# A bidirectional RWKV-7 layer step: the order of the scan's products on TensorE, and the PSUM bank of the state update

**Profiler page.** One profiled execution on the slowest core, in us unless ns is written; L12 is line 12 of the kernel. 1 busy time (PEld: TensorE's weight loads), 2 busy tenths in 40 slices (PEclk: granted clock), 3 DMA queues, 4 the chain that ended last, 5 costly groups with the idle time before them and its releaser, 6 DMA issues.

```text
span 2865.1 us, 65324 instructions
## 1 busy us (share of the span) xinstructions
PE 2712.8 (95%) x27766; PEld 2543.0 (89%) x27766; DVE 1442.3 (50%) x2754; ACT 823.7 (29%) x1542; POOL 739.7 (26%) x883
## 2 busy tenths in 40 slices
PE   3899999999999979999999989999699999999997
PEld 2799999999999967778888879999699999999996
DVE  1355665655845725776666651542633333333334
ACT  3344243343342413333333330211411111111112
POOL 0311111111211215555555532212122212211221
PEclk8899999999999989999999999999899999999999
DMA  7324425425335254444444552212011111111101
GB/s 297 100 69 138 138 72 177 135 68 176 108 103 153 79 169 122 132 122 140 135 136 142 155 209 97 89 50 81 30 45 45 37 44 44 44 37 44 44 29 66
DMA packets 276308, 293.76 MB, mean 103 GB/s; under 512 B 76128, under 2 KB 215776, under 8 KB 275936
## 3 DMA queue, kind: packets, MB, share of 16 engines
q1 hardware_dynamic: 267104, 254.54, 28.9%
q0 software_dynamic: 7200, 28.84, 2.7%
q10 hardware_dynamic: 1760, 6.82, 0.6%
HBM read 198.76 MB, written 91.36 MB: 101 GB/s over the span
## 4 chain that ended last, share of the span: by engine, by line
PE 92%; issue 3%; DVE 3%; DMA 2%; ACT 1%; SPq 1%; POOL 0%; DVEq 0%; POOLq 0%; ACTq 0%
PE gbank L730 26%; PE inv L730 23%; PE bank L730 23%; PE ser L730 17%; PE inv L916 1%; DMA ring<-in_wblocks 1%; PE bank L903 1%; DVE gmat L1756 1%; DMA xt_d<-xt_s 0%; DVE xr L1588 0%; DVE xb L1993 0%; POOL wsp L693 0%; SPq L543 0%; SPq L544 0%; DVE yf L1816 0%
## 5 line engine op out<-in xcount | busy, mean ns | idle before, releaser
L693 POOL TENSOR_TENSOR wsp<-ring,wsp 128x1024 fp32r<-128x1024 f32 x88 | 215.8, 2453 | 842.2 <-ACT wsp L1464 819.1
L624 POOL TENSOR_TENSOR wsp<-ring,wsp 128x1024 fp32r<-128x1024 f32 x67 | 174.8, 2609 | 746.7 <-ACT wsp L1260 746.7
L730 PE MATMUL gbank<-xn_hi,wsp 128*128 128x384 f32 x1312 | 348.3, 339 | 18.9 <-DVE xn_lo L1950 18.2
L730 PE MATMUL bank<-xn_hi,wsp 128*128 128x384 f32 x1312 | 345.3, 337 | 0.4 <-POOL wsp L693 0.4
L730 PE MATMUL inv<-xn_hi,wsp 128*128 128x384 f32 x1312 | 343.5, 337 | 0.0
L730 PEld LDWEIGHTS gbank<-xn_hi,wsp 128*128 128x128 f32 x1312 | 239.5, 189 | 23.7 <-issue 15.7
L730 PEld LDWEIGHTS bank<-xn_hi,wsp 128*128 128x128 f32 x1312 | 238.3, 188 | 2.5 <-POOL wsp L693 0.7
L730 PEld LDWEIGHTS inv<-xn_hi,wsp 128*128 128x128 f32 x1312 | 237.9, 188 | 1.8 <-POOL wsp L624 1.1
L1464 ACT ACTIVATE wsp<-ring 128x1024 fp32r<-128x1024 f32 x88 | 92.6, 1052 | 465.0 <-PE inv L730 385.5
L730 PE MATMUL ser<-xn_hi,wsp 128*128 128x384 f32 x816 | 218.8, 342 | 5.4 <-DVE xr L1588 5.4
L730 PE MATMUL bank<-xn_lo,wsp 128*128 128x384 f32 x656 | 220.5, 336 | 1.4 <-issue 1.4
(11 more groups left out here) (380 smaller groups left out, 5295.0 us busy)
## 6 DMA issues: line engine op xcount, KB each, us to landing
ring<-in_wblocks SPq DMA_DIRECT2D x195, 512.0 KB, 3.6
ub<-op_d SPq DMA_DIRECT2D x144, 256.0 KB, 2.8
op_d<-ar SPq DMA_DIRECT2D x32, 576.0 KB, 5.4
op_d<-bk SPq DMA_DIRECT2D x32, 576.0 KB, 6.2
vb<-v_d SPq DMA_DIRECT2D x144, 64.0 KB, 3.0
xt_d<-xt_s POOLq DMA_DIRECT2D x8, 576.0 KB, 3.2
x_d<-zero SPq DMA_DIRECT2D x8, 576.0 KB, 6.8
v_d<-vn SPq DMA_DIRECT2D x8, 576.0 KB, 6.8
```

Of the source, the lines that this page charges most:

```text
L624: GT(wsp[s % 2][1][:], ring[(N_ADA_RING + s) % RING][:], wsp[s % 2][0][:].bitcast(F32), ALU.subtract).then_inc(S["wsplit_lo"], 1)
L693: nc.gpsimd.tensor_tensor(wsp[b % 2][1][:], ring[(N_MIX0 + b) % RING][:], wsp[b % 2][0][:].bitcast(F32), ALU.subtract).then_inc(S["wl_ok"], 1)
L730: return nc.tensor.matmul(out, lhsT, rhs, start=start, stop=stop)
```

**Timings so far.**

- time, median of three runs: 2875.52 us (2867.75 to 2883.12)
- profiled execution: its own time, its span: 2867.05 us, 2865.1 us
- TensorE matmul / weight load busy over the span: 2712.8 us (95%) / 2543.0 us (89%)
- VectorE / ScalarE / GpSimd busy over the span: 1442.3 us (50%) / 823.7 us (29%) / 739.7 us (26%)
- the scans: from about 1085 to 1680 us, 72 steps
- 1300 to 1400 us: matmul / weight load / VectorE / ScalarE / GpSimd busy: 99.72 / 81.83 / 70.33 / 38.89 / 53.03 us of 100
- granted TensorE clock there: 1.00

**Computes.**

```python
def step(S, inp):
    r_t, w_t, k_t, v_t, a_t, b_t = inp
    sa = jnp.einsum('bhvk,bhk->bhv', S, a_t)
    S = S * w_t[:, :, None, :] + sa[..., None] * b_t[:, :, None, :] + v_t[..., None] * k_t[:, :, None, :]
    return S, jnp.einsum('bhvk,bhk->bhv', S, r_t)
...
s_final, y = lax.scan(step, s0.astype(jnp.float32), (...), reverse=reverse)
```

**Modification.** ur's product with the gram matrix comes directly behind the transposes and opens the accumulation group, then the spread, and then the state's part of ur, which closes the group; the first gram matrix comes behind them. y's product with the state and the first two pieces of the second gram matrix move from between `left` and `serial_u` to behind `right`. The state update is written to the last quarter of the inverse's second PSUM bank and no longer to that of `ser`'s first bank, and it waits for VectorE's sum (`xt_ok`) and for ScalarE's two copies (`tt_ok`), which read the inverse's banks in this step.

```diff
--- before.py
+++ after.py
@@ -963,23 +963,25 @@
             def ur_state(u):
 
                 (p, j), q = divmod(u, NC), u % LOADS
-                serial_free(u)
                 if j < NC_LAT:
                     pe.wait_ge(S["s_ok"], 2 * (NC_LAT * p + j + 1))
                     for d in range(2):
                         for h in range(2):
                             hs = halves_of[h]
                             for b in halves_of:
-                                mm(ser[b, h, d * HD:(d + 1) * HD], ub[q][hs, d, 0, b], state[d][j % 2][hs, :], d == 0, False)
+                                ins = mm(ser[b, h, d * HD:(d + 1) * HD], ub[q][hs, d, 0, b], state[d][j % 2][hs, :], False, d == 1)
+                    ins.then_inc(S["ur_full"], 1)
 
             def serial_ur(u):
 
                 j, q, g = u % NC, u % LOADS, gmat[u % SETS]
+                serial_free(u)
                 for d in range(2):
                     for h in range(2):
                         for b in halves_of:
-                            ins = mm(ser[b, h, d * HD:(d + 1) * HD], g[:, d, h, 2, b], vb[q][:, d, halves_of[h]], j == NC_LAT and d == 0, d == 1)
-                ins.then_inc(S["ur_full"], 1)
+                            ins = mm(ser[b, h, d * HD:(d + 1) * HD], g[:, d, h, 2, b], vb[q][:, d, halves_of[h]], d == 0, j == NC_LAT and d == 1)
+                if j == NC_LAT:
+                    ins.then_inc(S["ur_full"], 1)
 
             def serial_u(u):
 
@@ -1010,11 +1012,14 @@
                 pe.wait_ge(S["u_ok"], u + 1)
                 pe.wait_ge(S["tok_ok"], u + 1)
                 if j != NC_LAT - 1:
+                    if in_flight(u):
+                        pe.wait_ge(S["xt_ok"], sums(round_of(u) + 1))
+                        pe.wait_ge(S["tt_ok"], u + 2)
                     for d in range(2):
                         for x in range(2):
                             for h in range(2):
                                 hs = halves_of[h]
-                                ins = mm(ser[hs, 0, 3 * P + d * HD:3 * P + (d + 1) * HD], tok[u % TOKS][:, h, 2 * d + x, :],
+                                ins = mm(inv[hs, 1, 3 * P + d * HD:3 * P + (d + 1) * HD], tok[u % TOKS][:, h, 2 * d + x, :],
                                          vb[q][:, d, hs] if x else up[:, h, d, :], x == 0, x == 1)
                     ins.then_inc(S["s_full"], 1)
 
@@ -1097,29 +1102,27 @@
                 if there(s + 1):
                     token_major(s + 1)
                 if serial:
-                    ur_state(s)
-                if ahead:
-                    gram(s + 4, 0, (0, 1, 2))
-                if serial:
                     serial_ur(s)
                     if j == 4:
                         pe.wait_ge(S["ada_ok"], p + 1)
                 for x in finals(s - 1):
                     spread(*x)
+                if serial:
+                    ur_state(s)
+                if ahead:
+                    gram(s + 4, 0, (0, 1, 2))
                 if inverses:
                     left(s)
-                if serial:
-                    y_state(s)
-                if ahead:
-                    gram(s + 4, 1, (0, 1))
                 if serial:
                     serial_u(s)
                     if j == 2:
                         modulation(p)
                 if inverses:
                     right(s)
+                if serial:
+                    y_state(s)
                 if ahead:
-                    gram(s + 4, 1, (2,))
+                    gram(s + 4, 1, (0, 1, 2))
                 for x in finals(s):
                     mean(*x)
                 if serial:
@@ -1800,7 +1803,7 @@
                     dve.wait_ge(S["sf_out"], 32 * p)
                 for d in range(2):
                     c = chunk(d, j)
-                    o = ser[:, 0, 3 * P + d * HD:3 * P + (d + 1) * HD]
+                    o = inv[:, 1, 3 * P + d * HD:3 * P + (d + 1) * HD]
                     if j < NC_LAT:
                         stt(state[d][1 - j % 2][:], o, gstep[:, p, d, c:c + 1], stg[:, d, :], mul, add).then_inc(S["s_ok"], 1)
                     else:
```

**After the run.** The edit cost 0.52% of the run time.

The changed kernel takes 2895.33 us (median of 11 runs, 2885.49 to 2898.07) against 2875.52 us before (11 runs in the same comparison, 2867.75 to 2885.87). The ratio is 1.0052, 95% interval 1.0037 to 1.0066: 11 to 19 us slower. The profiled execution took 2890.75 us, its span is 2888.8 us.

The account below looks back on a forecast made before the run. The prediction took TensorE to bound the scans, with the switch-gap gain eaten by the state update's wait: 50 steps times 0.4 us less 3 us is 17 us, or 2893 us, range 2864 to 2910.

Parts of the forecast that it names:

- some 50 steps: Scans: some 50 of 72 steps each get 0.4 us longer, as the state update waits for ScalarE's copies.
- the eight steps in which a modulation is computed: Scans: these eight steps do not get longer but gain 0.4 us each, taken as 3 us off the total.
- The chain it named: Scan step: first mask 0.66 us later, then scaling, sum and ScalarE's copies, ending 1345.05; the state update waits for them.
- The step of the state update: Scan step: the state update starts at 1345.15 instead of 1344.71, 0.4 us later, with about 0.1 us for the semaphore.
- Four terms: VectorE in a scan step: mask moved 0.66 us to end at 1342.74, scaling 1.26 us, sum 0.42 us, giving 1344.45.
- The gain: TensorE in the scans: the 0.39 us gap and one other switch go, 0.4 to 0.5 us a step if nothing becomes late.
- The way to the other side: Scans: VectorE catches up, the state update hardly waits, switch gaps save 0.3 us in 72 steps: 2854 us; faster given 0.2.

**Why the prediction was right, and where its sizes were off.**

**The main cause.** The changed kernel is 11 to 19 us slower. The slowdown is the state update's new wait for the inverse's sum and ScalarE's two copies. Three numbers show it: with the state update back in its old bank, and the new order kept, the kernel took 1.0002 times the time before (0.9976 to 1.0029); with the bank and the wait alone, in the old order, 1.0129 times; with the bank, the wait and the new order kept, but VectorE scaling the output ahead of the first mask, 1.0002 times. TensorE waits 14.3 us in 46 places for those copies in the changed kernel, 37.7 us in 62 places with the wait alone, and 1.0 us in two with the scaling ahead. The copies end late because VectorE's mask of the first gram matrix starts 0.84 us later than before, and the three operations that scale the output stand between it and the sum: with only these three moved ahead of the mask the copies end at 5.70 us of a step and not at 6.26. ScalarE's copies read the bank that the state update now writes, and the changed kernel makes it wait for them. By the Trainium skill, in "PSUM — Partial Sum Buffer", section "PSUM bank collisions raise a hardware error", two engines at one bank and the same partitions collide even at different columns. By that rule the wait is needed; no run here leaves it out, so the trace bears out only what it costs.

**The direction and the size.** The prediction was 2893 us: some 50 steps that each get 0.4 us longer, less 3 us for the eight steps in which a modulation is computed, 17 us in all. Measured were 2895.33 us, and a ratio of 1.0052, 11 to 19 us. In the two profiles the scans, to the start of the next stage, are 11.7 us longer; what the change adds beyond them, if anything, is not shown. The time is nearer to 2893 than the terms deserve, and that part is luck. The chain it named is the one that the trace shows: first mask late, scaling and sum behind it, then the copies, then the state update.

**The step of the state update was mis-sized.** It was put 0.4 us later than before (0.44 by the terms). It starts at 6.38 us of a step against 6.17, so 0.21 us later. Four terms were off. The mask starts 0.84 us later and not 0.66, because ur's part from the state, which also stands ahead of the first gram matrix as before, now has a gap of its own before it. The scaling takes 1.05 us and not 1.26: the 1.26 us of the step that the prediction read has a longer middle operation in it (0.57 us, where the changed kernel has 0.35). The scaling starts 0.08 us before the record of the mask ends, as it does in the kernel before, which the prediction read and did not take off. And the sum starts 0.09 us before the last scaling operation's record ends, so 0.42 us counts as 0.33. The last 0.03 us are in the adding up: the terms put the sum's end at 1344.42, and the prediction has 1344.45.

**The number of steps held.** The prediction let some 50 steps wait, and TensorE waits for the copies in 46 places, 0.3 us on average. The plain steps (units 0, 1, 3, 4 and 6 of a pair of heads) are 0.23 to 0.28 us longer and not 0.4, that of unit 8 is 0.34 us longer, with a wait of 0.48, and that of unit 5 is 0.2 us longer in its shortest cases and more where irregular gaps stand in it. The step of unit 7, which updates no state, is not longer: over the seven pairs of heads that another pair follows, it takes 7.8 us on average in both kernels. In the first pair of heads the wait shows in two steps only, and its nine steps together are 0.85 us shorter than before.

**The gain was mis-sized.** The prediction held that fewer switches between tile shapes and the lost 0.39 us gap ahead of ur's product would give 0.4 to 0.5 us a step if nothing became late. With nothing late (the state update in its old bank) a plain step takes 7.85 us against 7.94: 0.09 us, and the other kinds of steps gain 0.10 to 0.21 us. The modulation steps, where the wait is covered by the modulation's matmuls, gain 0.16 us instead of 0.4.

Counted from the start of one group of weight loads to that of the next, the account of a plain step is this. The first gram matrix takes 0.33 us less than before (0.71 against 1.04), as the switch behind it and the gap of 0.39 us are gone. But `left`, which follows it, takes 0.32 us more (0.67 against 0.35), `serial_u` 0.07 us more, and y's product with the state and the second gram matrix together 0.16 us less. That leaves 0.1 us. Of the other switches none fell away. The gap of 0.17 us behind the transposes now stands ahead of ur's product and no longer ahead of its part from the state, the one behind the spread now stands ahead of that part and no longer ahead of `left`, and the one ahead of `serial_u` follows `left` and no longer the second gram matrix.

So half of what `left` lost, 0.16 us, is that switch to `serial_u`, which only moved. The other half is a part of the old gap. The last moving operands of a gram matrix are 256 wide, and the reading that fits is that TensorE has streaming left to do behind them, whatever comes next. Before, that showed in the gap; now it shows inside `left`, which follows with the same tile shape. In the kernel before, `left` comes behind the spread:

```profile
1341.55 0.21 PEld L730 LDWEIGHTS inv<-xtb,gmat 64*64 64x64 f32 x8 [0.17 <-issue]
...
1341.66 0.33 PEld L730 LDWEIGHTS inv<-xtb,lm 64*64 64x64 f32 x16
```

In the changed kernel it comes behind the gram matrix:

```profile
1343.89 0.37 PEld L730 LDWEIGHTS inv<-xtb,gmat 64*64 64x64 f32 x8
1344.10 0.29 PE L730 MATMUL inv<-xtb,gmat 64*64 64x64 f32 x8
1344.16 0.33 PEld L730 LDWEIGHTS inv<-xtb,lm 64*64 64x64 f32 x16
```

Its first eight weight loads take 0.27 us to the next group where they took 0.11, and the first matmul starts 0.21 us behind its weights. So of the 0.39 us 0.16 stayed here. With the first gram matrix put ahead of ur's product again, the gap of 0.39 us was back and these eight loads took 0.12. The Trainium skill says in "TensorEngine Tiling (Array Packing)", section "Key Properties", that a change of tiling mode drains TensorE. The trace agrees, with gaps of 0.17 us at most such changes of this step. That work still streaming is not saved by avoiding the change is worked out from these rows, and no run tests it alone.

**The way to the other side** was that VectorE catches up and the state update hardly waits. It did not happen by itself. When VectorE was made to catch up, the kernel took the time of before (1.0002 times, 0.9975 to 1.0029) and not the 2854 us that this case named. It counted on 0.3 us less in each of 72 steps, and a plain step is 0.09 us shorter. In the profile even that small gain is used up, by idling of TensorE for which the profile names no cause: 9.6 us in the scans, against 2.0 us in the kernel before.

**What to carry to other kernels.**

When a product moves to another PSUM bank, look up when the last reader of that bank ends in the step: 0.6 us in each of 62 steps was the price of a bank that is read just when it is to be written. When TensorE's order changes, redo the order of the engine that follows it: VectorE idled 1.47 us ahead of the late mask with three ready operations queued behind it, and moving them ahead brought the time back to that of before. An engine that idles at one place can be the one that is waited for at the next. An idle gap in the weight loads is not all to be gained by a new order: of 0.39 us ahead of ur's product 0.09 us a step was gained, and 0.16 came back inside the group that took its place. And what stands between a product and the use of its copy is cover, to be counted before it is moved.

**What the runs showed of the hardware that was not expected.**

The same MLP code, at a granted clock of 1.00 in all of them, ran at three paces: 1156 matmuls in 200 us in the profiled execution of the kernel before, 1147 in those with the bank alone and with the scaling ahead, 1134 in those of the changed kernel, with the bank put back and with the first gram matrix ahead. That is 1.9% between the ends, some 11 us over the later stages of the two main profiles, and as large as the effect under study. The scans do not follow it: a plain step took 7.85 us both in the profile at 1134 (bank put back) and in one at 1147 (scaling ahead). What sets the pace stays open, and so does the cause of TensorE's idling in the scans for no reason shown, 2.0 us in two of the profiles and 7.2 and 9.6 us in two others. For a change of half a per cent the stage that it touches has to be compared, and the whole time by many runs.
